# A two-layer decoder trunk on eight cores: the order of the head, one norm matmul and the refetch of kept outputs are changed

## The chip, the cores and the metric

The program runs on all 8 cores of one Trainium2 chip. Each core takes one sequence of the batch of 8 and shares nothing with the others but the memory behind the DMA engines. The metric is the device time of the slowest core, in microseconds (us).

## What is computed

```
x: (8, 2048, 1024) f32      c: (8, 1024)
per layer:  shift, scale, gate = split(silu(c) @ ada_w + ada_b)
            h = rms_norm(x) * (1 + scale) + shift
            x = x + gate * Mixer(h)
layer 0:    val, glu, z = split(h @ w_in);  u = val * sigmoid(glu)
            u = causal depthwise conv, 31 taps;  u = silu(layer_norm(u))
            y = (u * silu(z)) @ w_out
layer 1:    three groups (window, dilation) = (128,1) (512,4) (2048,16), 16 heads of 64
            q, k rms-normed; softmax with ALiBi; groups merged by their denominators
            y = (merged * silu(z)) @ w_out
```

## The kernel before

The five engines each run a program of their own, written out by hand. They meet through semaphores alone, so the order on an engine is the order of the code, and an instruction that waits holds back all that stand behind it.

**Head of layer 0.** x has 16 tiles of 128 rows (`xs`, 0.5 MB each), loaded by SyncE (SP) in one run of 16 DMAs (L359). Four tiles make a quarter `tg` of 512 columns of the transposed input `hT`. For each quarter ScalarE (ACT) squares the four tiles and takes a root (`norm_stats`, L751 and L758), VectorE (DVE) takes the reciprocal and scales two tiles (`norm_rstd`, L939 and L948), GpSimd (POOL) scales the other two (L1316), TensorE (PE) transposes eight blocks into banks 4 to 7 (`transposes`, L461), and DVE copies them to `hT` (L989). PE then multiplies silu(c) by the first two parts of `ada_w` (`modulation`, L414); POOL loads these as 8 DMAs, four behind its scaling of quarter 0 and four behind that of quarter 1. After that each block of `hT` gets its scale and shift in place (`hT_scale`: ACT L790, DVE L996).

**Projections and convolution.** There are 32 projection tiles (`ag_tile`, L485, 16 matmuls each): tile n is channel block cc = n // 4 and quarter r = n % 4. ACT takes a sigmoid (L803), DVE the product u (L1036), SP writes u to memory (L365) and reads a whole cc back in another layout (L382, at the places of `READ_AT`). The convolution of tile n - `CONV_LAG` follows tile n (L502), and DVE evicts it (L1045). Its tap matrices are built by DVE (L1018) and POOL (L1351). POOL also loads the projection weights `w0` into two slots (L1334), the taps (L1340) and the z weights (L1373). When the 32 tiles are done, z tiles (L533) take their place, and the convolution's last `CONV_LAG` tiles run beside them. Later parts of `ada_w` are loaded by `load_later` (L1304) and used by `later` (L438, L414), between z tiles and the turned tiles of the layer norm.

**Layer 1** is eight passes, one per pair of heads, of NI = 40 steps. A step has one item (`project`, L630 and L617), at fixed distances the norm sum of a q item (`norm_sum`, L583), the scores of a pack 13 steps back (L665), and the weighted values 16 steps back (`values`, L682 and L691). ACT squares each q (L870), does exp on scores (L895) and twice a pass a pair of SiLU gates (L876). The merged result `uT` of the first seven passes is kept in memory, and read back into `hT` at the end (L393) for the output projection (L699). Five output tiles get 7 of their 8 matmuls early (`out_nearly`), between the last score steps.

Of the kernel before, what the change touches and what calls it, by code (L numbers as in the profile page):

```python
# [160 lines left out]

NREG = 3
# [4 lines left out]
FIRST_OUT = STEPS - 2 * NEARLY + 1  # L167
# [22 lines left out]
def build():  # L190
# [7 lines left out]
    w0s_in = [nc.alloc_semaphore(f"w0s_in{i}") for i in range(2)]  # L198
# [8 lines left out]
    uT_in = [nc.alloc_semaphore(f"uT_in{i}") for i in range(7)]  # L207
# [68 lines left out]
    wsl = [ar.alloc([8, 256], BF16) for _ in range(2)]  # L276
    ub = ar.alloc([16, 128], BF16)
# [77 lines left out]
    def sp_program(e):  # L355
        e.dma_start(out=vecs[:, :], in_=vecs_d).then_inc(sem["vecs_in"], 16)
        e.dma_start(out=cT[:, :], in_=cT_d).then_inc(sem["cT_in"], 16)
        for tt in range(NT):
            e.dma_start(out=xs[:, tt, :], in_=x_c[rem(tt)]).then_inc(xy_moved[tt], 16)  # L359

        for n in range(34):
            cc, r = divmod(n, 4)
            if n < 32:
                e.wait_ge(sem["u"], n + 1)
                e.dma_start(out=u_d[cc, 4 * r:4 * r + 4].rearrange("q c i -> c q i"), in_=ub[:, 4 * r:4 * r + 4, :]  # L365
                            ).then_inc(u_moved[r], 16)
# [8 lines left out]
            if cb is not None:  # L375
# [4 lines left out]
                for k in range(4):  # L380
                    e.wait_ge(u_moved[k], 16 * (cb + 1))
# [19 lines left out]
    def pe_program(e):  # L401
# [40 lines left out]
        def transposes(l, tg, xnb, blocks=range(8)):  # L442
# [9 lines left out]
            for c in blocks:  # L452
                pb = 4 + c % 4 if l == 0 else (6 if tg == 3 else 2) + c % 2
                if l == 0:
                    take(pb, "hT_raw", 8 * tg + c + 1)
                else:
                    take(pb, ("hT_act", "hT_dve")[c % 2], (8, 24)[c % 2] + 4 * tg + c // 2 + 1)
# [9 lines left out]
        for tg in range(4):  # L467
            transposes(0, tg, xn0[tg % 2])
# [234 lines left out]
        def out_nearly(n):  # L703
            if n == 0:
                for kc in range(7):
                    e.wait_ge(uT_in[kc], 16)
# [4 lines left out]
        for t in range(STEPS):  # L711
# [6 lines left out]
            if is_kind(t - 1, "q"):  # L718
# [6 lines left out]
            if at and at[1] >= NP0:  # L725
                values(*at)
            if item_at(t) and 0 <= t % NI - TURN0 < 4:
                turn(t // NI, t % NI - TURN0)
            k, odd = divmod(t - FIRST_OUT, 2)
            if 0 <= k < NEARLY and not odd:  # L730
                out_nearly(k)

        e.wait_ge(sem["uT"], 64)
        for n in range(32):
            if n < NEARLY:
                mm = out_part(n, (7,))
            else:
                take(n % 8, "og", 32 + n + 1)
# [4 lines left out]
    def act_program(e):  # L743
# [37 lines left out]
        for tg in range(4):  # L781
            norm_stats(tg, xn0[tg % 2])

        def hT_scale(tg):
            if tg == 0:
                e.wait_ge(sem["modA"], 1)
            for c in (0, 4):
                dst = hT[:, c, tg * 512:(tg + 1) * 512]
                e.wait_ge(sem["hT_raw"], 8 * tg + c + 1)
                e.activation(out=dst, in_=dst, func=AF.Identity,  # L790
                             scale=modA[:, 0, c:c + 1], bias=modT[:, 0, c:c + 1]).then_inc(sem["hT_act"], 1)

        hT_scale(0)


        e.wait_ge(sem["vecs_in"], 16)
        for n in range(32):
            if n < 3:
                hT_scale(n + 1)
# [3 lines left out]
            e.activation(out=sig[n % 2][:, :], in_=banks[2 + n % 2][:, :], func=AF.Sigmoid).then_inc(sem["sig"], 1)  # L803

# [130 lines left out]
    def dve_program(e):  # L935
# [56 lines left out]
        def hT_scale(tg):  # L992
            for c in (1, 2, 3, 5, 6, 7):
                dst = hT[:, c, tg * 512:(tg + 1) * 512]
                e.wait_ge(sem["hT_raw"], 8 * tg + c + 1)
                e.tensor_scalar(out=dst, in0=dst, scalar1=modA[:, 0, c:c + 1], scalar2=modT[:, 0, c:c + 1],  # L996
                                op0=ALU.mult, op1=ALU.add).then_inc(sem["hT_dve"], 1)

        for tg in range(4):
            norm_rstd(0, tg, xn0[tg % 2])  # L1000
            hT_evict(tg)
# [550 lines left out]
```

## Time and profile before

| what | value |
|---|---|
| time, median of 3 runs | 1194.72 us (1193.24 to 1195.62) |
| profiled execution, its own time | 1194.52 us |
| its span, slowest core (5) | 1192.8 us |
| spans of the other cores | 1177.6 to 1189.5 us |
| PE busy | 1101.9 us, 92% of the span |
| ACT, DVE, POOL busy | 742.9, 838.4, 260.3 us |
| HBM read, written | 115.60 MB, 16.25 MB |

The span runs from the first to the last instruction of a core; the time is 1.7 us longer. All stretches below are microseconds from the start of core 5's span.

### The profile page before, as it was taken

What the parts mean: (1) busy time and instruction counts of PE and PEld (TensorE: products, weight loads), DVE (VectorE), ACT (ScalarE), POOL (GpSimd) and SP (SyncE); (2) the same over time, 40 slices, a digit from 0 to 9 for tenths busy, and PEclk for the clock granted to TensorE, in tenths of its full rate; (3) what the DMA queues carried; (4) which work ended last, traced back from release to release, by engine and by line L of the source; (5) the groups of instructions that cost most, each with busy time, mean ns of one, the idle gap of its engine ahead of it and who ended that gap; (6) DMA issues with size and microseconds to landing.
All of it is one profiled execution on the core that took longest, in us unless ns stands there. A gap on an engine that the chain in (4) does not pass through costs nothing.

```text
span 1192.8 us, 29010 instructions; the slowest of 8 cores (1177.6 to 1192.8 us)
## 1 busy us (share of the span) xinstructions
PE 1101.9 (92%) x9633; PEld 673.7 (56%) x9633; DVE 838.4 (70%) x1386; ACT 742.9 (62%) x1600; POOL 260.3 (22%) x291
## 2 busy tenths in 40 slices
PE   1289998999998999999999999999999999999898
PEld 1244554556554566656666656567566566666543
DVE  2444777954896658867867768867867867876686
ACT  4321111244664588888887887887887887887810
POOL 2303344310233312212112112212111211111100
PEclk9779999999999999999999999999999999999799
DMA  9927687285304503213213113211221130320533
GB/s 227 212 51 140 115 143 139 41 141 84 60 1 76 102 10 59 39 27 59 37 28 59 37 28 54 42 28 30 45 48 28 37 59 12 54 42 5 161 124 159
DMA packets 66238, 84.86 MB, mean 71 GB/s; under 512 B 37296, under 2 KB 42032, under 8 KB 66096
## 3 DMA queue, kind: packets, MB, share of 16 engines
q0 software_dynamic: 22032, 48.87, 25.9%
q1 hardware_dynamic: 44064, 34.14, 9.9%
q8 instruction: 84, 1.38, 0.5%
q14 instruction: 58, 0.48, 0.1%
HBM read 115.60 MB, written 16.25 MB: 111 GB/s over the span
## 4 chain that ended last, share of the span: by engine, by line
PE 80%; DMA 7%; ACT 3%; issue 3%; DVE 3%; SPq 1%; POOL 1%; DVEq 0%; ACTq 0%; POOLq 0%
PE bank L630 36%; PE bank L617 8%; PE bank L485 8%; PE bank L665 6%; PE bank L699 4%; PE bank L691 3%; DMA xs<-x 3%; PE bank L546 3%; PE bank L682 2%; PE bank L533 2%; DMA arena<-ada_w 2%; PE bank L583 2%; SPq L359 1%; DMA conv_in<-arena 1%; PE bank L502 1%
## 5 line engine op out<-in xcount | busy, mean ns | idle before, releaser
L630 PE MATMUL bank<-hT,arena 128*128 128x512 bf16 x2048 | 484.2, 380 | 0.5 <-ACT arena L847 0.5
L630 PEld LDWEIGHTS bank<-hT,arena 128*128 128x128 bf16 x2048 | 192.9, 98 | 187.3 <-issue 2.5
L895 ACT ACTIVATE arena<-bank,arena 128x256 bf16<-128x256 f32 (+1 forms) x768 | 276.1, 423 | 18.7 <-PE bank L665 17.4
L1176 DVE SCALAR_TENSOR_TENSOR arena<-bank,gq,arena 128x512 bf16<-128x512 f32 x192 | 208.5, 1128 | 84.9 <-ACT arena L850 84.1
L1418 POOL TENSOR_TENSOR arena<-arena 128x512 bf16<-128x512 bf16 x96 | 99.6, 1039 | 491.5 <-DVE arena L1200 491.5
L485 PE MATMUL bank<-hT,arena 128*128 128x512 bf16 x512 | 118.7, 389 | 7.2 <-ACT hT L790 4.7
L617 PE MATMUL bank<-arena,hT 128*128 128x128 bf16 x2048 | 124.7, 219 | 0.0
L665 PE MATMUL bank<-arena 128*128 128x256 bf16 (+1 forms) x768 | 119.6, 251 | 4.2 <-ACT arena L895 3.7
L617 PEld LDWEIGHTS bank<-arena,hT 128*128 128x128 bf16 x2048 | 119.9, 106 | 3.0 <-issue 1.9
L1228 DVE TENSOR_TENSOR arena<-arena 128x512 bf16<-128x512 bf16 x176 | 83.6, 475 | 51.4 <-ACT arena L895 50.3
L847 ACT ACTIVATE arena<-bank,epsb 128x512 f32<-128x512 f32 x96 | 66.0, 687 | 79.2 <-PE bank L583 78.4
L665 PEld LDWEIGHTS bank<-arena 128*128 128x128 bf16 x768 | 64.6, 98 | 54.9 <-issue 6.8
L485 PEld LDWEIGHTS bank<-hT,arena 128*128 128x128 bf16 x512 | 50.0, 100 | 66.1 <-issue 13.8
L803 ACT ACTIVATE arena<-bank 128x512 f32<-128x512 f32 x32 | 19.1, 597 | 106.9 <-PE bank L485 96.3
L870 ACT ACTIVATE arena<-bank 128x512 bf16<-128x512 f32 x96 | 57.3, 597 | 24.2 <-PE bank L630 22.7
L691 PE MATMUL bank<-arena 128*128 128x128 bf16 (+1 forms) x512 | 71.3, 242 | 0.1
L1200 DVE CAST arena<-bank 128x512 bf16<-128x512 f32 x96 | 66.0, 687 | 0.0
L850 ACT ACTIVATE arena<-arena 128x512 f32<-128x512 f32 x96 | 60.4, 629 | 8.8
L1376 POOL DMA_DIRECT2D arena<-w x80 | 43.7, 549 | 85.8 <-PE bank L630 64.5
L546 PE MATMUL bank<-arena 128*128 128x512 bf16 x256 | 59.8, 379 | 1.3 <-DVE arena L1128 1.3
L461 PE MATMUL bank<-cstb,arena 128*128 128x128 bf16 x128 | 14.1, 310 | 50.3 <-POOL arena L1316 50.3
L533 PE MATMUL bank<-hT,arena 128*128 128x512 bf16 x256 | 59.2, 379 | 1.3 <-DVE arena L1036 1.3
(119 smaller groups left out, 1530.3 us busy)
## 6 DMA issues: line engine op xcount, KB each, us to landing
arena<-w POOLq DMA_DIRECT2D x80, 256.0 KB, 5.1
arena<-ada_w POOLq DMA_DIRECT2D x24, 512.0 KB, 8.5
xs<-x SPq DMA_DIRECT2D x16, 512.0 KB, 19.2
y<-xs SPq DMA_DIRECT2D x16, 512.0 KB, 2.6
arena<-w POOLq DMA_DIRECT2D x8, 512.0 KB, 9.8
conv_in<-arena SPq DMA_DIRECT2D x32, 128.0 KB, 5.7
arena<-conv_in SPq DMA_DIRECT2D x8, 512.0 KB, 6.1
arena<-wo POOLq DMA_DIRECT2D x16, 256.0 KB, 6.1
```

What stands on the lines that cost most here:

```text
L485: mm = e.matmul(banks[b][:, :], lhsT=wsl[cc % 2][:, dc, 128 * half:128 * half + 128], rhs=hT[:, dc, r * 512:(r + 1) * 512], start=(dc == 0 ...
L533: mm = e.matmul(banks[n % 4][:, :], lhsT=zsl0[cc][:, dc, :], rhs=hT[:, dc, t4 * 512:(t4 + 1) * 512], start=(dc == 0), stop=(dc == 7))
L546: mm = e.matmul(banks[pb][:, :], lhsT=gt(t4, kc)[:, tt % 4 * 128:tt % 4 * 128 + 128], rhs=wo0s[:, kc, (n % 2) * 512:(n % 2 + 1) * 512], st ...
L617: mm = e.matmul(banks[b][:, blk * 128:(blk + 1) * 128], lhsT=hT[:, dc, 512 * r + first:512 * r + last:by], rhs=w[:, dc, :], start=(dc == 0 ...
L630: mm = e.matmul(banks[b][:, :], lhsT=w[:, dc, :], rhs=hT[:, dc, r * 512:(r + 1) * 512], start=(dc == 0), stop=(dc == 7))
L665: mm = e.matmul(out, lhsT=keys[:, o:o + 128], rhs=queries, start=True, stop=True)
L691: mm = e.matmul(out, lhsT=Vt[g][:, kb, 64 * h:64 * h + 128], rhs=p_, start=False, stop=False, skip_group_check=True)
L847: e.activation(out=sdt[:, :], in_=banks[NORM_BANK[it]][:, :], func=AF.Ln, scale=1.0 / 64, bias=epsb[:, 0:1]).then_inc(sem["ln_q"], 1)
L895: x = e.activation(out=dst[:, off:off + ncol], in_=banks[4 + a % 2][:, off:off + ncol], func=AF.Exp, scale=rk)
L1176: a = e.scalar_tensor_tensor(out=dst.rearrange("p (j i) -> p j i", j=4), in0=banks[ITEM_BANK[it]][:, :].rearrange("p (i j) -> p j i", j=4) ...
L1228: e.tensor_tensor(out=pt, in0=pt, in1=em[:, None, :].broadcast_to([128, 2, 256]), op=ALU.mult).then_inc(sem["pmask"], 1)
L1418: e.tensor_tensor(out=dst, in0=src, in1=src, op=ALU.mult).then_inc(sem["ksq"], 1)
```

## The change

**Head.** SP issues x tiles 0 to 7, then waits until all of `ada_w`'s second part has landed, and issues tiles 8 to 15. POOL issues the 8 `ada_w` DMAs and w0 of cc 0 and 1 first of all. Only quarters 0 and 1 are normalised, transposed and scaled ahead of the projections. Projection tiles go in the order `AG_ORDER`: cc 0 and 1 alternate over quarters 0, 1, 2, 3. Quarters 2 and 3 are squared behind the sigmoids of tiles 1 and 2, and transposed behind tiles 3 and 5, and their blocks are scaled straight out of the banks. w0 of cc 2 gets a third slot. `CONV_LAG` goes from 9 to 10, and POOL issues each later w0 behind a tap matrix rather than ahead of it.

**Layer 1.** The norm sum of one q item in each pass (item 23, the first after the z items) is issued after the scores and values of its step.

**End.** The kept outputs are read back as 4 quarters of 7 DMAs of a quarter of the size, each quarter as soon as the last item that reads its columns of `hT` is done. The early output tiles stand at steps 8·NI+1, +4, +7, +10 and the last one, where they stood at the last step and 2, 4, 6 and 8 before it.

```diff
-CONV_LAG = 9
-READ_AT = {4 * _cc + 5: _cc for _cc in range(8)}
+CONV_LAG = 10
+AG_ORDER = [(n % 2, n // 2) if n < 8 else divmod(n, 4) for n in range(32)]
+READ_AT = {7: 0, 9: 1}
+READ_AT.update({4 * _cc + 5: _cc for _cc in range(2, 8)})
+W_SLOT = (0, 1, 2, 1, 0, 1, 0, 1)
...
-FIRST_OUT = STEPS - 2 * NEARLY + 1
+OUT_AT = {8 * NI + 1 + 3 * k: k for k in range(4)}
+OUT_AT[STEPS - 1] = 4
...
         for tt in range(NT):
+            if tt == 8:
+                e.wait_ge(ada_in[1], 64)
             e.dma_start(out=xs[:, tt, :], in_=x_c[rem(tt)]).then_inc(xy_moved[tt], 16)
...
-        for tg in range(4):
-            transposes(0, tg, xn0[tg % 2])
+        for tg in range(2):
+            transposes(0, tg, xn0[tg])
...
                 ag_tile(n)
+                if n in (3, 5):
+                    transposes(0, (n + 1) // 2, xn0[(n + 1) // 2 % 2])
...
-        e.wait_ge(sem["item_mm"], 8 * NI)
         for r in range(4):
+            e.wait_ge(sem["item_mm"], 7 * NI + LAST_USE[r])
             e.wait_ge(uT_out[r], 112)
-        for hp in range(7):
-            e.dma_start(out=hT[:, hp, :], in_=uT_d[hp]).then_inc(uT_in[hp], 16)
+            for hp in range(7):
+                e.dma_start(out=hT[:, hp, r * 512:(r + 1) * 512], in_=uT_d[hp][:, r * 512:(r + 1) * 512]).then_inc(uT_in[r], 16)
...
             e.activation(out=sig[n % 2][:, :], in_=banks[2 + n % 2][:, :], func=AF.Sigmoid).then_inc(sem["sig"], 1)
+            if n in (1, 2):
+                norm_stats(n + 1, xn0[(n + 1) % 2])
+            if n in (3, 5):
+                hT_scale((n + 1) // 2)
...
+        for tg in range(2):
+            load_ada(tg)
         load_w(0)
+        load_w(1)
         load_taps(0)
```

What stands on ScalarE in the head of the changed program: L825 is the sigmoid, L771 a square, L778 the root of a quarter, and L813 the scaling of a block.

```order
L825 ACTIVATE arena<-bank 128x512 [waits ag_mm]
L771 ACTIVATE arena,ss<-xs 128x1024 [waits hT_tr,xy_moved8]
L771 ACTIVATE arena,ss<-xs 128x1024 [waits xy_moved9]
L771 ACTIVATE arena,ss<-xs 128x1024 [waits xy_moved10]
L771 ACTIVATE arena,ss<-xs 128x1024 [waits xy_moved11]
L778 ACTIVATE ss<-ss,epsb 128x4 [waits ss]
L825 ACTIVATE arena<-bank 128x512 [waits ag_mm,u]
L771 ACTIVATE arena,ss<-xs 128x1024 [waits hT_tr,xy_moved12]
...
L778 ACTIVATE ss<-ss,epsb 128x4 [waits ss]
L825 ACTIVATE arena<-bank 128x512 [waits ag_mm,u]
L813 ACTIVATE hT<-bank,modT,modA 128x512 [waits hT_tr] x2
```

The first row is the sigmoid of tile 1 and the last that of the scaling of quarter 2; before, all squares and roots stood ahead of the first sigmoid (the squares of tiles 13 to 15, which stand behind that of 12, are not shown).

On TensorE, the projection tiles of the changed program (L500) and the transposes of quarter 2 (L476) from tile 2 on:

```order
L500 MATMUL bank<-hT,arena 128x512 [waits hT_act,hT_dve,u,sig]
L500 MATMUL bank<-hT,arena 128x512 x15
L500 MATMUL bank<-hT,arena 128x512 [waits u,sig]
L500 MATMUL bank<-hT,arena 128x512 x15
L476 MATMUL bank<-cstb,arena 128x128 [waits xn_pool,xn_dve,hT_raw]
...
L476 MATMUL bank<-cstb,arena 128x128 [waits hT_act]
L476 MATMUL bank<-cstb,arena 128x128 x3
L500 MATMUL bank<-hT,arena 128x512 [waits hT_act,hT_dve,u,sig]
L500 MATMUL bank<-hT,arena 128x512 x15
```

Tiles 2 and 3 now stand between the transposes of quarters 1 and 2, and tile 4 waits for quarter 2's scaled blocks; before, no transpose stood behind a projection tile.

In each pass of layer 1 on TensorE, at step 24 (L617 and L634 the item, L583 and L600 the norm sum, L665 and L682 the scores), first before and then changed:

```order
L617 MATMUL bank<-arena,hT 128x128 x31
L583 MATMUL bank<-arena,cstb 128x512 [waits sq,k_kept]
L665 MATMUL bank<-arena 128x256 [waits pexp]
L665 MATMUL bank<-arena 128x256
L630 MATMUL bank<-hT,arena 128x512 [waits sz1]
```

```order
L634 MATMUL bank<-arena,hT 128x128 x31
L682 MATMUL bank<-arena 128x256 [waits pexp]
L682 MATMUL bank<-arena 128x256
L600 MATMUL bank<-arena,cstb 128x512 [waits sq,k_kept]
L647 MATMUL bank<-hT,arena 128x512 [waits sz1]
```

The norm sum has moved behind two score matmuls; no values stand at this step.

## Rows read from the trace of the kernel before

**Rows 1.** The cores, span and mean granted clock of two

```profile
core 3: 1177.6 us, clock 0.987
core 5: 1192.8 us, clock 0.978
```

**Rows 2.** Timeline of PE, head: start, length, line, shapes, count [idle before <-releaser]

```profile
60.83 3.57 PE L461 MATMUL bank<-cstb,arena 128*128 128x128 bf16 x32 [15.02 <-POOL arena L1316]
70.80 9.70 PE L485 MATMUL bank<-hT,arena 128*128 128x512 bf16 x32 [3.00 <-ACT hT L790]
82.15 27.79 PE L485 MATMUL bank<-hT,arena 128*128 128x512 bf16 x128 [1.65 <-ACT hT L790]
```

**Rows 3.** Stages: busy us (x) per engine, PEclk, DMA share, GB/s

```profile
20.00:40.00 20.00, 7.14 (x64) 6.67 (x64) 12.48 (x25) 11.59 (x22) 11.61 (x13) 1.00 1.00 272
60.00:75.00 15.00, 11.16 (x170) 8.37 (x171) 7.87 (x23) 2.93 (x4) 1.55 (x3) 0.50 0.42 71
```

**Rows 4.** Timeline of ACT, head

```profile
17.25 1.06 ACT L751 ACTIVATE arena<-xs 128x1024 bf16<-128x1024 f32 x1 [4.15 <-DMA xs<-x]
...
20.80 1.28 ACT L758 ACT_TABLE_LOAD   x1
22.09 0.30 ACT L758 ACTIVATE ss<-ss,epsb 128x4 f32<-128x4 f32 x1
...
23.33 1.04 ACT L751 ACTIVATE arena<-xs 128x1024 bf16<-128x1024 f32 x1
...
45.93 1.06 ACT L751 ACTIVATE arena<-xs 128x1024 bf16<-128x1024 f32 x1 [3.75 <-DMA xs<-x]
...
55.28 1.06 ACT L751 ACTIVATE arena<-xs 128x1024 bf16<-128x1024 f32 x1 [3.25 <-DMA xs<-x]
...
78.42 0.60 ACT L803 ACTIVATE arena<-bank 128x512 f32<-128x512 f32 x1
```

**Rows 5.** DVE: head timeline, then the bank-to-hT scaling of layer 1

```profile
37.21 1.42 DVE L989 COPY hT<-bank 128x512 bf16<-128x512 bf16 x4 [0.42 <-PE bank L461]
...
57.28 2.22 DVE L948 TENSOR_SCALAR arena<-xs,rs 128x1024 bf16<-128x1024 f32 x2 [0.18 <-DVE rs L939]
...
L1116 DVE TENSOR_SCALAR hT<-bank,modA,modT x16: 801/806/811, 323.4 to 390.7; 128x512 bf16<-128x512 f32 x16
```

**Rows 6.** Timeline of PE, from the last projection tiles to the z tiles

```profile
187.52 5.30 PE L485 MATMUL bank<-hT,arena 128*128 128x512 bf16 x16 [2.50 <-DMA arena<-w]
...
198.08 0.83 PE L502 MATMUL bank<-arena 128*128 128x128 bf16 x12 [1.14 <-DMA arena<-conv_in]
...
210.85 1.89 PE L533 MATMUL bank<-hT,arena 128*128 128x512 bf16 x8 [1.30 <-DVE arena L1036]
...
227.05 1.89 PE L533 MATMUL bank<-hT,arena 128*128 128x512 bf16 x8
```

**Rows 7.** Last z weight load on POOL, and its time to landing

```profile
221.58 0.59 POOL L1373 DMA_DIRECT2D arena<-w0z  x1
...
DMA to landing us min/median/max: 3.7/3.7/3.7
```

**Rows 8.** Timeline of PE, third later part of ada_w

```profile
255.59 1.03 PE L438 MATMUL bank<-arena 128*128 128x256 bf16 x8 [0.39 <-DMA arena<-ada_w]
```

**Rows 9.** Waits of PE for squares (us, times, longest); timeline at step 24 of a pass

```profile
PE bank L583 <- ACT arena L870: 10.3, 8, 1.3
...
614.47 0.38 PE L665 MATMUL bank<-arena 128*128 128x256 bf16 x2
614.69 1.89 PE L630 MATMUL bank<-hT,arena 128*128 128x512 bf16 x8
```

**Rows 10.** Last score steps: ACT and PE timelines

```profile
1122.91 1.14 ACT L895 ACTIVATE arena<-bank,arena 128x128 bf16<-128x128 f32 x4 [0.26 <-PE bank L665]
...
1131.21 1.58 ACT L895 ACTIVATE arena<-bank,arena 128x256 bf16<-128x256 f32 x4 [1.60 <-PE bank L665]
...
1133.96 1.14 ACT L895 ACTIVATE arena<-bank,arena 128x128 bf16<-128x128 f32 x4 [1.17 <-PE bank L665]
...
1127.54 3.14 PE L699 MATMUL bank<-arena,hT 128*128 128x512 bf16 x7
```

More of the change, by code:

```diff
@@ L76, in rem @@
     return q // 4 + 4 * (q % 4)
-CONV_LAG = 9
-READ_AT = {4 * _cc + 5: _cc for _cc in range(8)}
+CONV_LAG = 10
[3 more added lines that the diff above has]
+W_SLOT = (0, 1, 2, 1, 0, 1, 0, 1)
+W_COUNT = [W_SLOT[:cc + 1].count(W_SLOT[cc]) for cc in range(8)]
 Z_PRE, Z_ROOT, Z_ROW = 20, 14, 17
@@ L160 @@
 NORM_BANK = {it + 1: ITEM_BANK[it] for it in TRIPLES}
+LATE_NORM = [it for it, (kind, _, _) in enumerate(ITEMS) if kind == "q" and it > ITEMS.index(("z", 0, 3))][0]
 NREG = 3
@@ L166 @@
 NEARLY = 5
-FIRST_OUT = STEPS - 2 * NEARLY + 1
+OUT_AT = {8 * NI + 1 + 3 * k: k for k in range(4)}
+OUT_AT[STEPS - 1] = 4
+LAST_USE = [max(it for it, (_, _, r_) in enumerate(ITEMS) if r_ == r) + 1 for r in range(4)]
 def item_at(t):
@@ L197, in build @@
     later_in = [nc.alloc_semaphore(f"later_in{i}") for i in range(2)]
-    w0s_in = [nc.alloc_semaphore(f"w0s_in{i}") for i in range(2)]
+    w0s_in = [nc.alloc_semaphore(f"w0s_in{i}") for i in range(3)]
     w0z_in = [nc.alloc_semaphore(f"w0z_in{i}") for i in range(8)]
@@ L206, in build @@
     uT_out = [nc.alloc_semaphore(f"uT_out{i}") for i in range(4)]
-    uT_in = [nc.alloc_semaphore(f"uT_in{i}") for i in range(7)]
+    uT_in = [nc.alloc_semaphore(f"uT_in{i}") for i in range(4)]
     def dram(name, shape, kind="ExternalInput"):
@@ L453, in transposes @@
                 pb = 4 + c % 4 if l == 0 else (6 if tg == 3 else 2) + c % 2
-                if l == 0:
+                if l == 0 and tg < 2:
                     take(pb, "hT_raw", 8 * tg + c + 1)
+                elif l == 0 and c in (3, 7):
+                    take(pb, "hT_act", 2 * tg + c // 4 + 1)
+                elif l == 0:
+                    take(pb, "hT_dve", 6 * tg + c - c // 4 + 1)
                 else:
@@ L704, in out_nearly @@
             if n == 0:
-                for kc in range(7):
-                    e.wait_ge(uT_in[kc], 16)
+                e.wait_ge(uT_in[0], 112)
                 e.wait_ge(sem["wo1_in"], 128)
@@ L717, in pe_program @@
                 transposes(1, 3, xn1, (2 * (t - LAST_TURN), 2 * (t - LAST_TURN) + 1))
-            if is_kind(t - 1, "q"):
+            late = (t - 1) % NI == LATE_NORM
+            if is_kind(t - 1, "q") and not late:
                 norm_sum(t - 1)
@@ L726, in pe_program @@
                 values(*at)
+            if is_kind(t - 1, "q") and late:
+                norm_sum(t - 1)
             if item_at(t) and 0 <= t % NI - TURN0 < 4:
                 turn(t // NI, t % NI - TURN0)
-            k, odd = divmod(t - FIRST_OUT, 2)
-            if 0 <= k < NEARLY and not odd:
-                out_nearly(k)
+            if t in OUT_AT:
+                out_nearly(OUT_AT[t])
         e.wait_ge(sem["uT"], 64)
@@ L780, in act_program @@
         e.activation(out=sc2[:, :, 1], in_=cT[:, :], func=AF.Silu).then_inc(sem["silu_c"], 1)
-        for tg in range(4):
-            norm_stats(tg, xn0[tg % 2])
+        for tg in range(2):
+            norm_stats(tg, xn0[tg])
         def hT_scale(tg):
@@ L1055, in dve_program @@
                         channel_stats(q, 1)
-            k, part = divmod(n - 5, 4)
-            if n >= 5 and k < 8 and part < 2:
+            k, part = divmod(n - 6, 4)
+            if n >= 6 and k < 8 and part < 2:
                 tap_matrix(2 * k, part)
```

86 lines of the change are left out of this document (52 added, 34 removed).

## The prediction, made before the changed kernel ran

> **What bounds the kernel now.** I read the cores first: core 5 ends last, 15.2 us behind core 3 [rows 1], so the median follows core 5 and what slows it. Then the stages and PE's timeline, since PE is busy for 92% of the span. In layer 1 PE hardly waits. Its idle time lies in four places, and the change touches all four: the head, where PE has no projection until 70.80 and runs without a gap only from 82.15 [rows 2]; the end of the projections, where it waits for DMAs [rows 6]; one wait in each pass of layer 1 [rows 9]; and the last score steps, which go at ACT's pace [rows 10]. All my sums are against the profiled execution's own time, 1194.5, which is within 0.2 of the median of the runs.
>
> **Head, what it removes.** Before, the last x tile lands at 55.28 (ACT squares it there [rows 4]) and the first projection starts at 70.80 [rows 2]: 15.5 us for root, scaling, transposes, modulation and the scaling of hT. The changed head waits for x tile 7 in place of tile 15, and the 15.5 stay. When does tile 7 land? Now ada_w is beside it from the start. Two tiles that came beside ada_w landed 55.28 - 45.93 = 9.35 apart, 4.7 each [rows 4]. Tile 2 landed at 17.25 with w0 beside it, as ada_w will be [rows 4], so tile 7 comes at 17.25 + 5 x 4.7 = 41. ada_w itself is 8 such transfers, about 9 + 8 x 4.7 = 46, and is wanted only after the transposes of quarter 1, near 50; that hides it by 4 us, and each us beyond costs one. The first projection starts at 41 + 15.5 = 56.5, and the first two tiles take 9.7 as before [rows 2], because PE comes out of idling at half clock, 1.2 GHz (granted 0.50 in that stage [rows 3]). Tile 1 ends at 66.2, against 80.5.
>
> **Head, what it adds.** Behind tile 1 stands on ACT, in this order: sigmoid 0.6, four squares of 1.04, a table load 1.28 and root 0.30, a table load and sigmoid 1.9, the same squares and root again [rows 4]. A table load comes each time that root and sigmoid take turns: four, where there were two. That is 0.7 + 4.2 + 1.6 + 1.9 + 4.2 + 1.6 = 14.2. DVE then has the reciprocal and two scalings, 2.6 with its start [rows 5], the product of tile 3, under 0.8 by the bank read [rows 5] (I take 0.7), and only then the six blocks of quarter 2. A scaling out of a bf16 bank is not in the trace: below it lies the copy, 1.42 / 4 = 0.36, above it the scaling out of an f32 bank, 0.81 [rows 5]. I take 0.45, near the copy, since the bytes are the copy's, so 2.7 for six (2.1 to 4.9). Sum 20.3 with 0.1 for a start; tile 4 begins at 86.5. PE has only tiles 2 and 3 (6.9) and the transposes in that time, so it idles some 10 us. Before, tile 4 began at 82.15 + 2 x 27.79 / 8 = 89.1 [rows 2]. So up to here the change wins 2.6. Queued behind DVE's late product and scaling are only tile 4 and what follows.
>
> Tiles 4 and 5 then start from half clock again: 9.7, not 6.9. Behind tile 5 come the transposes and the scaling of quarter 3, with no work of PE beside them: sigmoid and product 1.4, six blocks 2.7, a start 0.4, 4.5 in all (3.8 to 6.7). Tile 6 begins at 86.5 + 9.7 + 4.5 = 100.7, against 96.0 before. **The head loses 4.7.** In bounds: x tile 7 from 39 to 44, the scalings 0.36 to 0.81, the second slow start 0 to 2.8: from -1 to +11.
>
> **Projections and z.** PE is full from there to 184 in the trace. Then core 5 waits 2.50 for w0, has its next tile at 5.30 in place of 3.6, and waits 1.14 for the read of conv_in [rows 6]: 5.3 in all. That w0 is now issued ahead of its neighbours' taps, z weights and later ada_w on POOL's queue, and the lag of 10 gives each conv_in read one more tile of 4.1. I take all 5.3 as gone (1 to 5.3). Core 3 has no such waits, so it does not gain here. The 1.30 wait for DVE's product [rows 6] goes too: the long tap matrix now starts after product 31, not ahead of it. Against this, the convolution ends one z tile (1.73) later in PE's order. The last z weight is issued behind POOL's last tap matrix at 221.58, lands 3.7 later at 225.3, and is read at 227.05 [rows 7, 6]: 1.8 to spare, and the convolution tile that frees that matrix is now 2.4 (z and conv) nearer: 0.6 lost. The third later part of ada_w already makes PE wait 0.39 [rows 8]; wo0 and it are issued after the last convolution, 1.73 later, less the 0.6: 1.3 more (0 to 1.7). Sum: -5.3 - 1.3 + 0.6 + 1.3 = **-4.7**.
>
> **Norm sum.** PE waits eight times, 10.3 in all, for ACT's square [rows 9]. ACT is late there because of the gates' table loads, and the square's end does not move. What moves is the work that fills the wait: only the two score matmuls, 614.69 - 614.47 = 0.22 [rows 9]. 8 x 0.22 = **-1.8** (0 to -1.8), not -10.3; no values stand there.
>
> **End.** In the last 13 steps ACT's exp and logarithms set the pace. In two places ACT idles 1.60 and 1.17 because an early output tile of PE stands ahead of the scores, one of them 3.14 long at half clock (1.7 to 1.9 at full) [rows 10]; three shorter idles of 0.26 are the same clock. With the four early tiles three steps apart from step 8·NI+1, each lies beside ACT's denominators and three exps, some 4 us, against 1.7 + 1.8 of PE, and PE stays busy enough to keep full clock. Gain 2.8 + 0.8 = 3.6, less 0 to 1.7 if the clock has dropped when the last 27 tiles start, as PE now has little in the last five steps. I take **-2.8**. The quarter reads are off PE's path: the last weight of wo1 and quarter 0 are in before step 8·NI+1.
>
> **Sum:** +4.7 - 4.7 - 1.8 - 2.8 = -4.6. But the slowest core can change, and the cores that gain no DMA waits are 3 to 15 us below, so it stays core 5 or 6. Forecast 1194.5 - 4.6 = 1189.9, say **1190**.
>
> **Rivals.** (a) *x tiles 8 to 15 are late* (slower). They are issued only at about 46, beside three w0 and two taps. At 4.7 each they would land until 46 + 2 + 8 x 4.7 = 86; I count on about 69, as the other queue runs empty. They decide once tile 15 lands after 78, where ACT squares it; at 86 the chain behind it (square, root, 2.6, 0.7, 2.7) puts tile 4 at 95 rather than 86.5: 1190 + 8.5 = 1198.5. Against it: alone, tiles came under 2 apart. (b) *The engines carry both streams faster.* They are full, at 272 GB/s landed [rows 3], which speaks against it; but were tile 7 in by 33, all of the head moves 8 and the time is 1182. The Trainium skill, "DMA: Bandwidth & Descriptors", section "Anatomy of one DMA", fits a transfer as 2.0 us plus bytes over 436 GB/s; by that the 12.6 MB of half of x and both ada_w parts take some 31 us and tile 7 is in by 33. Rows 3 and 4 have less. (c) *The DMA waits at 184 to 198 stay*, since the same bytes still meet in that stretch: the 5.3 come back, 1195, no change that can be told. (d) *The change does not start earlier at all*: ada_w lands after 50 and holds the modulation; at 54, 1194.
>
> **How the numbers follow.** Forecast 0.5, (a) 0.13, (b) 0.07, (c) 0.18, (d) 0.12. The bounds of the forecast's own terms give 1185 to 1196. A measurement here tells about 0.2%, 2.4 us, from no change. Below 1192.3 lie four fifths of the forecast's share, (b), and some of (c) and (d): 0.57. Above 1197.1 lie (a) and a little of the rest: 0.16. The range 1184 to 1198 leaves out most of (b) and half of (a).
>
> **What would show it.** Right: first projection at 55 to 58 on core 5; four table loads on ACT between tile 1 and tile 4; PE idle some 10 us between tiles 3 and 4 but for transposes; tile 6 later than 96; no wait for w0 or conv_in over 1 us; eight waits for the square of about 1.07 in place of 1.29; final output start about 2.8 nearer to the last item. Wrong: PE finding quarter 2 scaled when tile 3 ends, or x tile 7 well before 39 or after 44.

## The result, and the profile after

The changed kernel takes 1206.7 us (two runs, 1206.64 and 1206.79) against 1193.98 before (1192.11 to 1195.62): a ratio of 1.011, with a 95% interval of 1.0083 to 1.0137. It is slower by some 13 us, where 1190 was forecast, and lies outside the range of 1184 to 1198. Two more runs of it, and some of other kernels here, went at a lower granted clock on one half of the chip or both and are left out of all times below.

The cores first: span and mean granted clock of the changed kernel.

```profile
core 1: 1205.1 us, clock 0.985
...
core 3: 1203.7 us, clock 0.984
...
core 6: 1198.5 us, clock 0.978
```

Before, core 3 ended 15.2 before core 5 [rows 1]. Now all eight lie within 6.6. So the comparison of slowest cores hides part of the loss: every core is worse, and those that had next to no DMA waits before (0, 3, 4 and 7) are worse by most, PE's end by 19 to 26 us against 9 to 20 on the others. I therefore read each stage on all eight cores, from PE's timelines (start of the first and end of the last instruction of each kind; means, us):

| stage of PE | before | after | change |
|---|---|---|---|
| start to first projection | 68.7 | 55.2 | -13.5 |
| first projection to end of the last | 133.0 | 162.1 | +29.1 |
| first z tile to first output tile of layer 0 | 75.5 | 80.9 | +5.4 |
| from there to the first v item of layer 1 in pieces (L617, L634) | 118.6 | 118.7 | +0.1 |
| that to the end of the last such item | 707.2 | 705.5 | -1.7 |
| that to PE's end | 75.5 | 73.9 | -1.6 |
| PE's end | 1179.1 | 1196.8 | +17.7 |

Of the two late parts, the one in layer 1 gains what it was said to (1.7 of 1.8), the end 1.6 of 2.8 in the mean. The whole loss lies ahead of 300 us, so the rest of the reading is there. PE's timeline in the head of core 5, changed kernel (L500 projection, L476 transpose, L517 convolution):

```profile
55.38 16.77 PE L500 MATMUL bank<-hT,arena 128*128 128x512 bf16 x64 [3.08 <-ACT hT L813]
75.77 1.86 PE L476 MATMUL bank<-cstb,arena 128*128 128x128 bf16 x16 [3.62 <-POOL arena L1348]
83.34 1.92 PE L476 MATMUL bank<-cstb,arena 128*128 128x128 bf16 x16 [5.71 <-DVE hT L1025]
86.59 9.61 PE L500 MATMUL bank<-hT,arena 128*128 128x512 bf16 x32 [1.34 <-ACT hT L813]
96.05 1.06 PE L476 MATMUL bank<-cstb,arena 128*128 128x128 bf16 x16
98.42 1.51 PE L476 MATMUL bank<-cstb,arena 128*128 128x128 bf16 x16 [1.32 <-DVE hT L1025]
101.27 17.43 PE L500 MATMUL bank<-hT,arena 128*128 128x512 bf16 x80 [1.34 <-ACT hT L813]
125.71 1.44 PE L517 MATMUL bank<-arena 128*128 128x128 bf16 x12 [7.02 <-DMA arena<-conv_in]
126.95 4.80 PE L500 MATMUL bank<-hT,arena 128*128 128x512 bf16 x16
```

Convolution tile 0 before (L502), with no wait:

```profile
109.77 0.83 PE L502 MATMUL bank<-arena 128*128 128x128 bf16 x12
```

The first seven rows are the head as forecast: projections at 55.38 (56.5 forecast), tile 4 at 86.59 (86.5), tile 6 at 101.27 (100.7; before 96.0). The last two rows were not forecast at all: convolution tile 0 waits 7.02 for its input. All eight cores have it, 5.1 to 7.2 long. Behind it the granted clock is 0.50 for a while: that tile takes 1.44 in place of 0.83, and the projection tile behind it 4.80 in place of 3.62.

What holds the data back is seen in the queues. First GpSimd's (POOL's) timeline on core 5, then SyncE's DMA issues (L376 writes a product, L393 reads a channel block):

```profile
108.88 1.15 POOL L1368 DMA_DIRECT2D arena<-w  x2 [20.48 <-PE bank L500]
112.16 0.53 POOL L1375 DMA_DIRECT2D arena<-taps  x1 [2.13 <-PE bank L500]
112.67 0.55 POOL L1414 DMA_DIRECT2D arena<-w0z  x1
```

```profile
L376 SPq DMA_DIRECT2D conv_in<-arena x1: 360/360/360, 106.6 to 106.6; - x1
DMA to landing us min/median/max: 2.0/2.0/2.0
...
L376 SPq DMA_DIRECT2D conv_in<-arena x1: 359/359/359, 110.0 to 110.0; - x1
DMA to landing us min/median/max: 13.4/13.4/13.4
...
L393 SPq DMA_DIRECT2D arena<-conv_in x1: 2148/2148/2148, 110.6 to 110.6; - x1
DMA to landing us min/median/max: 14.8/14.8/14.8
```

Before, core 5 read channel block 0 (L382) in a quieter stretch:

```profile
L382 SPq DMA_DIRECT2D arena<-conv_in x1: 610/610/610, 98.5 to 98.5; - x1
DMA to landing us min/median/max: 4.7/4.7/4.7
```

In the changed kernel a product's write takes 2.0 us at 106.6 and 13.4 at 110.0. Between them POOL has issued two w0 loads of 512 KB back to back, and taps and a z weight follow. The read of channel block 0 is issued at 110.6 and lands at 125.4. Such bursts are not new: before, the write issued at 104.7, beside taps, a z weight and one w0, took 9.6. But the read of block 0 had been issued ahead of it, at 98.5.

The second new loss repeats. VectorE (DVE), then POOL, then PE on core 5 (L1048 and L1386 are the two engines' tap matrices, L1064 the product):

```profile
146.24 1.75 DVE L1048 TENSOR_TENSOR arena<-arena,cstb 128x1536 bf16<-128x1536 bf16 x1
...
150.37 7.05 DVE L1048 TENSOR_TENSOR arena<-arena,cstb 128x1536 bf16<-128x1536 bf16 x1
157.34 0.68 DVE L1064 TENSOR_TENSOR arena<-bank,arena 128x512 bf16<-128x512 f32 x1
```

```profile
150.44 5.35 POOL L1386 TENSOR_TENSOR arena<-arena,cstb 128x3072 bf16<-128x3072 bf16 x1
```

```profile
158.27 3.61 PE L500 MATMUL bank<-hT,arena 128*128 128x512 bf16 x16 [1.12 <-DVE arena L1064]
```

Alone, DVE's matrix takes 1.75 (first row). Here both engines start theirs together, and DVE's ends 1.63 behind POOL's. The product behind it is late, and PE waits 1.1 three times (at 158, 176 and 194), on every core. The pair (L1351 and L1018) met before too:

```profile
148.06 5.30 POOL L1351 TENSOR_TENSOR arena<-arena,cstb 128x3072 bf16<-128x3072 bf16 x1 [7.37 <-PE bank L502]
```

```profile
149.36 5.61 DVE L1018 TENSOR_TENSOR arena<-arena,cstb 128x1536 bf16<-128x1536 bf16 x1
```

But there POOL's stood 1.30 ahead, DVE's took 5.61, and PE did not wait for the product behind it.

The third is the z stage. PE on core 5:

```profile
226.52 0.83 PE L517 MATMUL bank<-arena 128*128 128x128 bf16 x12 [1.30 <-DVE arena L1077]
...
238.53 1.44 PE L517 MATMUL bank<-arena 128*128 128x128 bf16 x12 [2.27 <-DVE arena L1077]
240.16 2.76 PE L548 MATMUL bank<-hT,arena 128*128 128x512 bf16 x8 [0.19 <-DMA arena<-w0z]
...
271.98 1.21 PE L449 MATMUL bank<-arena 128*128 128x256 bf16 x8 [2.12 <-DMA arena<-ada_w]
```

Before:

```profile
223.99 0.83 PE L502 MATMUL bank<-arena 128*128 128x128 bf16 x12 [1.67 <-DVE arena L1045]
```

There the evictions made PE wait 1.67 once, and the clock held. Now it is 1.30 and 2.27, ada_w is 2.12 late where it was 0.39 [rows 8], and behind these last two waits PE goes at half clock (granted 0.50) for a while: a z tile takes 2.76 in place of 1.89. Over the 82 us of this stage the granted clock is 0.96 where it was 1.00, worth 3.3 us.

In layer 1, the place of [rows 9] (L600 is the norm sum, L682 the scores):

```profile
629.68 0.38 PE L682 MATMUL bank<-arena 128*128 128x256 bf16 x2 [0.69 <-ACT arena L921]
630.28 0.38 PE L600 MATMUL bank<-arena,cstb 128*128 128x512 bf16 x1 [0.22 <-ACT arena L896]
```

The wait of 1.29 is now 0.69 for the scores' exp and 0.22 for the square, with the score matmuls between. Eight passes come out 1.75 shorter on each core (707.2 to 705.5), against 1.8 forecast.

At the end, PE of core 5 (L716 is the output projection):

```profile
1147.50 1.67 PE L716 MATMUL bank<-arena,hT 128*128 128x512 bf16 x7
1151.27 1.24 PE L716 MATMUL bank<-arena 128*128 128x512 bf16 x5 [2.10 <-DVE arena L1282]
```

Before (L699):

```profile
1139.88 1.24 PE L699 MATMUL bank<-arena 128*128 128x512 bf16 x5 [0.24 <-DVE arena L1250]
```

ACT's idles of [rows 10] are gone, and the clock is 1.00 from 1126 to 1152, where it was 0.74 in the like stretch (1111 to 1137). But PE now has one early tile for the very end, where two stood, and waits 2.10 for the last merged result, against 0.24. From the last item to PE's end core 5 gained 3.3 (76.1 to 72.8), the mean of the cores 1.6: cores 1, 3 and 5 keep full clock there and take 72.8 to 72.9, the five others have one stretch at the lower clock and take 74.5 to 74.6.

### The profile page after: what moved, and what is told of

It reads as the page before. It is cut to its first block, busy times and chain, and to the rows that moved or that the text cites. A ratio compares the mean times of both kernels' runs of the same rounds, so it can differ in the third digit from the quotient of the medians.

```text
span 1205.1 us, 29000 instructions; the slowest of 8 cores (1198.5 to 1205.1 us)
## 1 busy us (share of the span) xinstructions
PE 1104.8 (92%) x9633; PEld 670.4 (56%) x9633; DVE 839.2 (70%) x1370; ACT 747.3 (62%) x1604; POOL 261.0 (22%) x291
## 4 chain that ended last, share of the span: by engine, by line
PE 80%; DMA 6%; ACT 5%; issue 4%; DVE 3%; POOL 2%; SPq 1%; DVEq 0%; ACTq 0%; POOLq 0%
PE bank L647 36%; PE bank L500 9%; PE bank L634 8%; PE bank L682 5%; PE bank L716 4%; PE bank L708 3%; PE bank L561 3%; DMA xs<-x 3%; PE bank L548 2%; PE bank L699 2%; PE bank L600 2%; ACT arena L921 1%; PE bank L517 1%; DMA arena<-ada_w 1%; DMA arena<-conv_in 1%
## 5 line engine op out<-in xcount | busy, mean ns | idle before, releaser
L647 PE MATMUL bank<-hT,arena 128*128 128x512 bf16 x2048 | 484.9, 380 | 0.5 <-ACT arena L873 0.5
L500 PE MATMUL bank<-hT,arena 128*128 128x512 bf16 x512 | 122.7, 398 | 9.1 <-ACT hT L813 5.8
L682 PE MATMUL bank<-arena 128*128 128x256 bf16 (+1 forms) x768 | 117.9, 248 | 8.0 <-ACT arena L921 7.4
L634 PE MATMUL bank<-arena,hT 128*128 128x128 bf16 x2048 | 124.7, 219 | 0.0
L634 PEld LDWEIGHTS bank<-arena,hT 128*128 128x128 bf16 x2048 | 119.9, 106 | 3.0 <-issue 1.9
L682 PEld LDWEIGHTS bank<-arena 128*128 128x128 bf16 x768 | 63.3, 97 | 59.1 <-issue 10.8
L825 ACT ACTIVATE arena<-bank 128x512 f32<-128x512 f32 x32 | 19.1, 597 | 115.9 <-PE bank L500 108.8
L500 PEld LDWEIGHTS bank<-hT,arena 128*128 128x128 bf16 x512 | 51.0, 102 | 71.0 <-issue 21.0
L548 PE MATMUL bank<-hT,arena 128*128 128x512 bf16 x256 | 62.2, 392 | 0.7 <-DMA arena<-w0z 0.7
L476 PE MATMUL bank<-cstb,arena 128*128 128x128 bf16 x128 | 12.5, 275 | 53.2 <-POOL arena L1348 45.2
```

What stands on the lines that cost most here:

```text
L500: mm = e.matmul(banks[b][:, :], lhsT=wsl[W_SLOT[cc]][:, dc, 128 * half:128 * half + 128], rhs=hT[:, dc, r * 512:(r + 1) * 512], start=(dc ...
L548: mm = e.matmul(banks[n % 4][:, :], lhsT=zsl0[cc][:, dc, :], rhs=hT[:, dc, t4 * 512:(t4 + 1) * 512], start=(dc == 0), stop=(dc == 7))
L634: mm = e.matmul(banks[b][:, blk * 128:(blk + 1) * 128], lhsT=hT[:, dc, 512 * r + first:512 * r + last:by], rhs=w[:, dc, :], start=(dc == 0 ...
L647: mm = e.matmul(banks[b][:, :], lhsT=w[:, dc, :], rhs=hT[:, dc, r * 512:(r + 1) * 512], start=(dc == 0), stop=(dc == 7))
L682: mm = e.matmul(out, lhsT=keys[:, o:o + 128], rhs=queries, start=True, stop=True)
```

## The experiments

Theory A: the loss is made of separate parts between tile 4 and 300 us (the late first read, the tap matrices that collide, the lag of 10), while the late parts gain. The rivals stand in each expectation. All ratios are against the kernel before, run on the same chip with them. It then took 1194.0 us (with changed), 1194.8 (with the runs from old head to statistics first), 1195.3 (POOL's order to before with lag 10) and 1192.7 (from changed with lag 9 on), so rows of different groups compare by their ratios and not by their times. The table has the end of the last projection, the length of the z stage and PE's end, as means over the eight cores of the profiled execution.

| kernel | median us | ratio (95%) | projections end | z stage | PE's end |
|---|---|---|---|---|---|
| before | | 1 | 201.7 | 75.5 | 1179.1 |
| changed | 1206.7 | 1.011 (1.0083 to 1.0137) | 217.3 | 80.9 | 1196.8 |
| old head | 1192.8 | 0.998 (0.9965 to 0.9996) | 203.1 | 76.2 | 1177.8 |
| head only | 1214.9 | 1.0151 (1.0125 to 1.0177) | 218.7 | 81.3 | 1202.8 |
| w0 apart | 1206.6 | 1.0089 (1.0065 to 1.0112) | 214.9 | 79.7 | 1192.7 |
| statistics first | 1204.3 | 1.0072 (1.0046 to 1.0099) | 213.8 | 80.3 | 1192.1 |
| POOL's order | 1203.1 | 1.0067 (1.004 to 1.0093) | 210.9 | 80.2 | 1189.3 |
| read at 6 | 1208.8 | 1.012 (1.0098 to 1.0143) | 218.1 | 80.9 | 1197.7 |
| three edits | 1194.1 | 0.9984 (0.9972 to 0.9995) | 205.3 | 79.0 | 1182.0 |
| before with lag 10 | 1204.9 | 1.0083 (1.0064 to 1.0102) | 212.7 | 80.8 | 1195.5 |
| changed with lag 9 | 1204.2 | 1.0117 (1.0075 to 1.0159) | 217.4 | 76.6 | 1192.5 |
| three edits, lag 9 | 1199.7, 1217.5 | 1.0141 (1.0033 to 1.025) | | | |
| held | 1191.0 | 0.9997 (0.9976 to 1.0017) | 204.8 | 76.5 | 1180.1 |
| held, new head | 1186.4 | 0.9951 (0.9932 to 0.9969) | 201.4 | 76.4 | 1177.0 |

**Old head and head only.** The diff of the change cut in two.

> The kernel before with only the late norm matmul and the changed end (refetch by quarters, early output tiles three steps apart). Theory A (the loss lies in the head and the convolution's start alone, and the two late parts gain as the stage times of the changed kernel show): layer 1 from its first item to its last gets 0.7 to 3.4 shorter, the stretch from the last item to the end 1.3 to 3.3 shorter, so 1188 to 1191.5. Rival B (the two late parts gain nothing by themselves, the shorter stretches came from other cores being the slow ones): 1194, ratio within 0.998 to 1.002.

> The changed kernel with the late norm matmul and the end put back as before, so the new head, the lag of 10 and the new places of the loads alone. Theory A: the whole loss and more, 1209 to 1213. Rival B (late parts gain nothing): 1206 to 1207.5.

The two late parts alone give 0.998, some 2 us faster. That is 1.3 above theory A's range and at the edge of rival B's, so the time alone doesn't decide. The stages do, each moved as A said: 707.2 to 705.5 in layer 1 on every core, 75.5 to 73.8 at the end. The new head with its lag and its loads alone costs 1.5%, 18 us, 2 more than A's range. The mean span of the eight cores, over all executions of this group of runs, agrees: 1186.6 before, 1183.4 with the late parts alone, 1206.7 with the head alone. So the loss is all there, and the late parts hide some of it.

**w0 apart.**

```diff
             if cc == 0:
                 load_w(3)
+            elif cc == 1:
                 load_w(4)
+                load_w(5)
```

> The changed kernel with the load of w0 of channel block 4 issued together with that of block 5 (behind the second GpSimd tap matrix), so that only one w0 load stands at tile 8 ahead of the first read of conv_in. Theory A (the writes of u and the read of conv_in take 13 to 14 us because two w0 loads of 1 MB, taps and a z weight were issued within 4 us beside them): the read lands some 4 us earlier, the wait at convolution tile 0 falls from 5.2-7.2 to 1-3.5, and with it the slower clock behind it; time 1199 to 1203. Rival B (the lag is too short for this order, since all of channel block 0 is only complete at tile 7, whatever is loaded): the wait stays 5 to 7 and the time 1205 to 1208.

The read lands 12.2 after its issue in place of 14.8 on core 5, and the wait falls to 4.4 there and to 3.6 from 6.1 in the mean (2.1 to 5.8), by about 2.5. That is theory A's direction and under its size: one load less doesn't make the transfer fast. The slowest core's time is in rival B's range (core 5 now waits 3.61 for ada_w), but PE's end is 4.1 earlier in the mean.

**Read at 6.**

```diff
-READ_AT = {7: 0, 9: 1}
+READ_AT = {6: 0, 8: 1}
```

> The changed kernel with the first two reads of conv_in issued behind products 6 and 8 rather than 7 and 9; channel block 0 is complete with product 6. Theory A (the read takes 14 us beside the two w0 loads and stands one tile later than it could): it is issued 3.4 us earlier, the wait at convolution tile 0 falls from 5.2-7.2 to 1.5-4 and part of the slow clock behind it goes; 1201 to 1204. Rival B (the engines' rate sets the landing, not the issue: all of those bytes land at the same time whatever their order): the wait stays 5 to 7 and the time 1205 to 1208.

```profile
L393 SPq DMA_DIRECT2D arena<-conv_in x1: 610/610/610, 108.6 to 108.6; - x1
DMA to landing us min/median/max: 14.9/14.9/14.9
```

The read of core 5 is issued 2.0 earlier, not 3.4, because it waits for the write of product 6 to land. It takes as long as in the changed kernel, so it lands 2.0 earlier and the wait falls from 7.02 to 5.19. On other cores it takes longer (16.5 on core 1 in place of 14.3, 16.4 on core 3 in place of 15.0), the mean wait is 5.9 where it was 6.1, and the time doesn't fall: rival B. The place of the read alone isn't the cause; the w0 loads follow it within 1 us, and it meets the same burst.

**Statistics first.** ACT's squares and root of quarter 2, and DVE's scaling, ahead of sigmoid and product 0.

```diff
         hT_scale(1)
-
+        norm_stats(2, xn0[0])
...
-            if n in (1, 2):
-                norm_stats(n + 1, xn0[(n + 1) % 2])
+            if n == 1:
+                norm_stats(3, xn0[1])
```

> The changed kernel with squares, root and scaling of quarter 2 ahead of the sigmoid and the product of tile 0 rather than behind those of tile 1; quarter 3 behind tile 1. Theory A (the idle time between tiles 3 and 6 is ACT's chain of squares, roots and table loads, two quarters in a row behind tile 1): two table loads fewer, quarter 2 transposed right behind tile 3, tile 4 at 77 to 80 rather than 86, tile 6 at 91 to 94 rather than 101; time 7 to 9 below the changed kernel, 1198 to 1200, the wait for conv_in staying. Rival B (x tiles 8 to 11, issued behind ada_w, land too late, after 60): ACT waits there, sigmoid 0 comes late, tile 4 at 84 to 87 and the time 1203 to 1207. Rival C: everything ahead of tile 8 comes earlier, but the read of conv_in then meets the last x tiles and lands no earlier, so the wait grows by what the head gained and the time stays 1206.

```profile
55.37 9.21 PE L500 MATMUL bank<-hT,arena 128*128 128x512 bf16 x32 [3.08 <-ACT hT L813]
69.22 8.75 PE L500 MATMUL bank<-hT,arena 128*128 128x512 bf16 x32 [4.63 <-DVE arena L1065]
```

Parts of all three theories show, and the time is in rival B's range. Tile 4 starts at 82.97 on core 5, between A (77 to 80) and B (84 to 87): x tile 11 is late, so sigmoid 0 and tile 2 are held, 4.63 here. Tile 6 starts at 95.14, 6.1 earlier than in the changed kernel, and the wait for conv_in stays at 7.39. PE's end moves 4.7 in the mean, the slowest core only 2.4.

**POOL's order.**

```diff
             if cc == 0:
                 load_w(3)
-                load_w(4)
-            elif cc < 4:
-                load_w(cc + 4)
+            elif cc < 5:
+                load_w(cc + 3)
```

> The changed kernel with each w0 load from block 4 on issued one GpSimd tap matrix later, behind the matrix that it stood ahead of, so that the matrices start earlier, and block 4's load stands apart from block 3's. Theory A (in the changed kernel the VectorE and GpSimd tap matrices start at the same moment, and VectorE's ends 1.75 after GpSimd's; starting GpSimd's 1.2 to 1.7 us earlier ends VectorE's as much earlier): the three waits of 1.1 for VectorE's product go, VectorE's matrix takes 5 to 6 in place of 7.05; with the earlier read as well (3.3 to 4.4 as with block 4 apart) 1200 to 1203. Rival B (VectorE's matrix is placed one tile later, and that alone makes the product late): the matrix may be shorter, the waits stay near 1, 1205 to 1207.

DVE, then POOL, core 5:

```profile
149.48 5.61 DVE L1048 TENSOR_TENSOR arena<-arena,cstb 128x1536 bf16<-128x1536 bf16 x1
```

```profile
148.18 5.30 POOL L1386 TENSOR_TENSOR arena<-arena,cstb 128x3072 bf16<-128x3072 bf16 x1 [7.82 <-PE bank L517]
```

Theory A: POOL's matrix starts 1.3 ahead of DVE's, DVE's takes 5.61 in place of 7.05, and none of the three waits is left. The edit also parts the w0 loads of blocks 3 and 4, as w0 apart did, and the wait for conv_in falls to 3.3 in the mean. Those 2.8 and the 3.3 of the three waits are most of the 6.4 by which the projections end earlier in the mean. The time, 1203.1, is at the upper end of A's range: core 5 still waits 5.05 for conv_in and 2.27 in the z stage.

**Three edits.** Statistics first, POOL's order and read at 6 together.

> The changed kernel with the early statistics of quarter 2, the later w0 loads and the earlier first reads together. Theory A (the losses of the changed kernel are separate places and add): the head gives 2 to 5, the read and the clock behind it 5 to 8, the product waits 3.4, so 1190 to 1196. Rival B (the head's gain turns into a longer wait for conv_in again, since the DMAs do not come earlier): 1197 to 1201.

Theory A, 1194.07: hardly different from the kernel before (0.9984). PE waits for conv_in on three cores only, 1.1 to 3.0 (2.56 on core 5). The read, issued at 107.3, lands 12.3 after issue, with one w0 load beside it. PE's end is 14.8 earlier than in the changed kernel; the three edits alone gave 4.7, 7.5 and -0.9, 11.3 in all. So the read at 6, worth nothing alone, seems to be worth some 3 here; no run has the other two edits without it.

**Before with lag 10.** The rest of the old kernel unchanged.

```diff
-CONV_LAG = 9
+CONV_LAG = 10
...
-            k, part = divmod(n - 5, 4)
-            if n >= 5 and k < 8 and part < 2:
+            k, part = divmod(n - 6, 4)
+            if n >= 6 and k < 8 and part < 2:
```

> The kernel before with the lag of the convolution at 10 and VectorE's tap matrices one tile later, nothing else; the head, the loads and the end stay. Theory A (the longer z stage of the changed kernel, 78.4 to 82.9 from the first z tile to the first output tile against 75.4 to 75.9, comes from this lag, which makes convolution tiles wait for VectorE's evictions behind its last tap matrices and moves the later ada_w): the stage takes 78 to 82 here too and the time is 1196 to 1200. Rival B (the stage is longer because of the places of the loads on GpSimd's queue): the stage stays within 1.5 of 75.9 and the time at 1193 to 1196.

PE's waits on core 5 (in all, times, longest) and rows of its timeline:

```profile
PE bank L485 <- DMA arena<-w: 7.4, 3, 3.2
```

```profile
220.33 0.83 PE L502 MATMUL bank<-arena 128*128 128x128 bf16 x12 [1.30 <-DVE arena L1045]
232.35 0.83 PE L502 MATMUL bank<-arena 128*128 128x128 bf16 x12 [2.27 <-DVE arena L1045]
```

The z stage grows from 75.5 to 80.8, the 80.9 of the changed kernel, with the same waits of 1.30 and 2.27. So the lag, with the VectorE matrices that move with it, makes it, not the head or the loads. It doesn't make the collision of the tap matrices: here POOL's still starts 1.3 ahead (137.36 and 138.66), and PE waits for no product. And the time is above A's range too: in the old order POOL issues each w0 behind a tap matrix that waits for a convolution tile, so a lag of one more tile makes w0 late on every core, 7.2 to 11.3 in all. The changed order of the loads avoids that, and pays for it with the burst and the collision above.

**Changed with lag 9.**

> The changed kernel with the lag of the convolution back at 9 and VectorE's tap matrices back at their tile, all else changed. Theory A (the lag of 10 is what made the z stage 3 to 7 us longer, as it did in the old head, and it put VectorE's matrix at the same moment as GpSimd's): the z stage takes 75.4 to 77, the three product waits go, the wait for conv_in at tile 0 grows by at most 3.5 as its place is one tile earlier; 1199 to 1203. Rival B (in the new head the z stage is long because of the loads' places): the stage stays at 80 to 83 and with the longer wait the time is 1206 to 1211.

The z stage is back at 76.6 and the product waits are gone, as A says. But the convolution starts one tile earlier, and the wait for conv_in grows to 7.9 to 11.0, by 3.5 in the mean. That takes back what the product waits gave: the projections end at 217.4 as before the edit. PE's end is 4.3 earlier in the mean; the time, 1204.2, lies between the two ranges. The lag of 10 was needed at the start and harmful at the end.

**Three edits with lag 9.**

> The kernel with early statistics, later w0 loads and earlier first reads (1194.07), with the lag at 9 as well. Theory A: z stage shorter by 5 to 7, wait for conv_in longer by up to 3.5, 1188 to 1193. Rival B (the z stage doesn't depend on the lag here): 1195 to 1198.

This one is inconclusive. It has only two times, 18 us apart, and in the profiled execution, the longer one, cores 4 and 5 ended 20 us behind the slowest of the others, so its stages stay out of the table. On the six others the wait for conv_in was 3.6 to 6.7 and the z stage 75.4 to 79.5.

**Held.** The three edits, lag 9, but the first convolution tile waits for tile 10:

```diff
+CONV_AT = {n: [n - CONV_LAG] for n in range(11, 32 + CONV_LAG)}
+CONV_AT[10] = [0, 1]
```

> The same with lag 9, but convolution tile 0 held until behind projection tile 10, where tiles 0 and 1 run together. Theory A (one more tile of cover for the first read and the short z stage can be had together): the wait for conv_in no longer than with the lag of 10 (0 to 3), z stage 75.4 to 77, 1186 to 1190. Rival B (two convolution tiles at once make VectorE's evictions late, so a new wait takes the place): same as without holding, 1188 to 1193.

The z stage is 76.5, the wait for conv_in 0.9 to 3.5 (2.4 in the mean, more than the 0.8 of the three edits), and no new wait for an eviction came, so both can be had. Of the time it shows nothing against the three edits: the ratios are 0.9997 and 0.9984. The time is above A's range and in rival B's.

**Held, new head.**

```diff
-                if n in (3, 5):
-                    transposes(0, (n + 1) // 2, xn0[(n + 1) // 2 % 2])
+                if n in (2, 4):
+                    transposes(0, n // 2 + 1, xn0[(n // 2 + 1) % 2])
...
-        load_taps(0)
         for tg in range(2):
             norm_scale(0, tg, xn0[tg])
+        load_taps(0)
+        norm_scale(0, 2, xn0[0])
         load_w(2)
         load_taps(1)
-        for tg in range(2, 4):
-            norm_scale(0, tg, xn0[tg % 2])
+        norm_scale(0, 3, xn0[1])
```

> The held version, with the transposes and scalings of quarters 2 and 3 behind tiles 2 and 4 rather than 3 and 5, and the loads of the taps and of the third w0 issued behind GpSimd's scalings so that x tiles 8 to 11 have less beside them. Theory A (ACT waits for x tile 11 until 66, and PE idles between tiles 5 and 6 because nothing lies beside the scaling): tile 2 starts 2 to 4 earlier and tile 6 another 2 to 4, 1181 to 1187. Rival B (conv_in again eats the head's gain): 1186 to 1190.

```profile
55.11 13.09 PE L502 MATMUL bank<-hT,arena 128*128 128x512 bf16 x48 [3.00 <-ACT hT L815]
...
76.69 8.97 PE L502 MATMUL bank<-hT,arena 128*128 128x512 bf16 x32
```

Tiles 0 to 2 run without a gap, tiles 3 and 4 follow at 76.69, and tile 6 starts near 92.8 (89.28 plus one tile of 3.5), 1.4 ahead of the held version and in place of 101.27. The median, 1186.4, is 0.5% under the kernel before: this is the fastest of all, and by the ratios some 19 us under the change that it mends. It is at the upper end of A's range and in B's too; the first wait for conv_in, 1.5 to 3.1, didn't grow, which speaks for A. Core 4 ends last in the profiled execution, since it waits 5.98 for a later conv_in.

## Why the prediction was wrong

The step that failed is **projections and z, -4.7**: it came out at +12.8 on core 5, 6.3 ahead of the z tiles and 6.5 in their stage. None of the rivals (a) to (d) has this either. By the prediction's own terms, on core 5:

- *First projection 56.5, tile 4 at 86.5, tile 6 at 100.7, the head loses 4.7*: right, 55.38, 86.59, 101.27, a loss of 5.2. In part this is luck: the first projection was 1.1 early, and the way from the end of tile 1 to tile 4 took 21.2 where 20.3 was summed, because the last block that PE waited for was ACT's, and PE began 1.1 behind DVE's last one. Four table loads stand on ACT between tiles 1 and 4 (at 70.16, 71.77, 77.89, 79.49), and six blocks scaled out of bf16 banks took 2.8, 0.46 each, where 0.45 was taken. Rivals (a), (b) and (d) did not come. The engines did not carry both streams faster: tile 7 of x was squared at 39.78, near the 41 that the rows of before gave. The Trainium skill, "DMA: Bandwidth & Descriptors", section "Anatomy of one DMA", has for DMAs that GpSimd issues a fit of 2.0 us plus bytes over 436 GB/s. The prediction's estimate of 33 from it, with SyncE's tiles of x in the same sum, does not agree with this trace.
- *All 5.3 of the DMA waits at 184 to 198 gone*: right in itself. No wait for w0, and none for a later conv_in, is left on any core, so rival (c) did not come. But the term said that the lag "gives each conv_in read one more tile", and for channel block 0 that was false. In the new order block 0 is complete with product 6, no longer 3. Its read moved from behind product 5 to behind product 7, and its use from tile 9 to tile 10: three tiles of cover where there were four, and tiles there take 3.45. Two w0 loads were released at the same moment. The price was 7.02 and the clock behind it, more than the 5.3 won, and it fell on the cores that had nothing to win too. Reading at 6 alone and w0 apart alone took 1.8 and 2.6 off it on core 5 (0.2 and 2.5 in the mean); with both, on top of the earlier head, core 5 waited 2.56.
- *"The long tap matrix now starts after product 31"*: that counted the last matrix alone. The other matrices moved a tile too, and POOL's, held behind a w0 load that waits for a projection tile and two more issues, started with them. Three waits of 1.1, 3.3 in all, were not in the sum. It took both: POOL's order alone removed them, and so did the lag of 9 alone.
- *Last z weight +0.6, third ada_w +1.3, DVE's product -1.3, about +0.6 for z in all*: the single terms were about right (0.19, 1.73 and -1.30), but the stage grew by 6.5. The terms left out are the convolution tile that the lag moves into it (0.65), the longer waits for evictions (1.30 and 2.27 where there was 1.67, so 1.9) and the clock behind the waits (3.3). Before with lag 10 shows that the lag alone does it.
- *Norm sum -1.8*: right, -1.75 on every core. The wait for the square is 0.22, not 1.07, because the rest of it is now a wait of the scores for their exp.
- *End -2.8*: 3.3 on core 5, 1.6 in the mean. ACT's idles went; the 2.10 behind the last early tile was not foreseen. The 1.6 more that five cores take is the prediction's own "0 to 1.7 if the clock has dropped".
- *It stays core 5 or 6*: core 1, and cores 3, 5 and 7 within 1.4 of it. That a given core is the slowest belonged to one execution: in the other runs of the kernel before each of the eight cores is the slowest at least once. Costs that every core has show in full only in the mean.

The sum, core 5, to PE's end: +5.2 for the head; +6.3 to the end of the projections (7.02 + 3.3 - 5.3 - 0.65 = 4.4, and 1.8 that the slow clock behind the wait adds, 1.44 and 4.80 in place of 0.83 and 3.62); +6.5 for z; -1.6 between the stages, which differs from core to core in both kernels; -1.8; -3.3: 11.3, as measured (1187.7 to 1199.1). What stays open is how much of the late reads is the w0 loads and how much the taps and z weight beside them; no run moved those alone.

## What to carry to other kernels

When work is reordered, take every consumer of it and count again, in tiles, what lies between the last producer and the first use; a lag that grows by one can still shrink the cover of its first transfer. Then list what the same event releases on the other queues, because the product writes and the read that were issued within 5 us of two weight loads took 12 to 15 us here, where the medians over the kernel are 4.1 for a write and 7.1 for a read. A lag is a cost at the far end as well: hold the first use back, and keep the rest as tight as it was. Here that brought the z stage back to 76.5 us, though the time of that edit can't be told from the spread. A loss that all cores share can look small by the slowest core, if that core alone had something to win.

## What the runs showed of the hardware

Two tap matrices, one on VectorE and one on GpSimd, don't run side by side: in the pairs shown, VectorE's ended 1.6 after GpSimd's, whether it started 1.3 later (5.61 long, before and in POOL's order) or at the same moment (7.05 long), where it takes 1.75 alone. GpSimd's took 5.30 to 5.35 in them. The Trainium skill, "SBUF — State Buffer", section "Who interferes with whom", says that a VectorE instruction with two inputs in SBUF contends with a GpSimd instruction that reads SBUF, and that issue order decides who blocks. That one of the two is blocked the rows agree with. That it is the later one they don't show: in the changed kernel VectorE's record starts 0.07 ahead (150.37 and 150.44), and it is VectorE's that is long.

An output DMA of 128 KB landed 2.0 us after its issue in a quiet stretch and 13.4 beside two weight loads of 512 KB, a conv_in read, taps and a z weight.
